# One more gate and up place in the expert weight ring, and the second block's held weights in two halves

### What is the reference?

```python
def swiglu(t, wg, wu, wd):
    return (jax.nn.silu(t @ wg) * (t @ wu)) @ wd      # 1024 -> 256 -> 1024

def moe_ffn(h, ...):                                   # routing as in the full text: top 8 of 64, sorted by expert
    ...
    def expert_block(args):
        tok, wb, e = args
        xb = t_pad[tok]
        yb = swiglu(xb, w_e_gate[e], w_e_up[e], w_e_down[e])
        return yb * wb[:, None]
    yb = lax.map(expert_block, ...)
    routed = jax.ops.segment_sum(yb.reshape(P, d), slot_tok, num_segments=T + 1)[:T]
    shared = swiglu(t, w_sh_gate, w_sh_up, w_sh_down)
    return (routed + shared)

x = x + ex(g_f) * rmsnorm(moe_ffn(hx, *moe_w), g_post_ffn[l])
```

### What was edited?

The ring gets a seventh place for gate and up (`NB = 7`). The room comes from `cur_g`, which is cut to half (four of the eight slices of k) and moved into `rows`, whose last gain row is stored to HBM and read back at the end. `cur_g` is filled twice in a pass: slices 0 to 3 as before, behind the gate and up products of the pass before; slices 4 to 7 during the pass, once TensorE has read slices 0 and 1 (2 and 3), and in VectorE's order behind the transpose of the next pass's rows and the index copy. Each filling is two copies of two slices, and TensorE waits for one at each even k. Two waits of the start are moved, and the final sums use other places of the ring.

```diff
-FIRST_KS = 3
+HELD_KS = KD // 2
-NB = 6
-ND = NB + 1
+NB = 7
+ND = 7
...
-            cur_g = wring[:, NB * EW:NB * EW + 2 * CW].rearrange("p (u k f) -> p u k f", u=2, k=KD)
+        cur_g = rows[:, 3072:5120].rearrange("p (u k f) -> p u k f", u=2, k=HELD_KS)
+        gain_row = xg0[:]
...
             load_down(NB - 1)
             sp.wait_ge(s_gu, NT)
+            load_gate_up(NB - 1)
+            arrived(NB - 2)
             load_gate_up(NB)
-            arrived(NB - 1)
             sp.wait_ge(s_dn, NT)
             load_down(ND)
             sp.wait_ge(s_tab, 1)
-            sp.wait_ge(s_gu, last_gate_up(ND - NB))
-            load_gate_up(ND)
...
             for t in range(NT):
                 if t == NT - 1:
-                    sp.wait_ge(s_gu, last_gate_up(NE - NB + 2))
+                    sp.wait_ge(s_gst, 16)
+                    sp.dma_start(gain_row, gain_kept.to_broadcast([P, D])).then_inc(s_grow[2], 16)
...
             def gate_up(p, q, w0):
-                pe.wait_ge(s_cgu, p * 2 + 1)
                 for k in range(KD):
-                    if k == FIRST_KS:
-                        pe.wait_ge(s_cgu, p * 2 + 2)
+                    if k % 2 == 0:
+                        pe.wait_ge(s_cgu, p * 4 + (k // 2 + 1))
                     for g in range(2):
...
-                                         xT[:, q, k, SUB * g:SUB * g + SUB], cur_g[:, :, k, :] if g else w[:, :, k, :],
+                                         xT[:, q, k, SUB * g:SUB * g + SUB],
+                                         cur_g[:, :, k % HELD_KS, :] if g else w[:, :, k, :],
                                          start=(k == 0), stop=(k == KD - 1))
+                    if k in (1, 3):
+                        last.then_inc(s_gur, 1)
...
             def copy_gate_up(e, w0):
...
-                for k0, k1 in ((0, FIRST_KS), (FIRST_KS, KD)):
-                    dve.tensor_copy(cur_g[:, :, k0:k1, :], w[:, :, k0:k1, :]).then_inc(s_cgu, 1)
+                for k in range(0, HELD_KS, 2):
+                    dve.tensor_copy(cur_g[:, :, k:k + 2, :], w[:, :, k:k + 2, :]).then_inc(s_cgu, 1)
+
+            def copy_later_gate_up(p, w0):
+                w = wring[:, bass.ds(w0, 2 * CW)].rearrange("p (u k f) -> p u k f", u=2, k=KD)
+                for k in range(0, HELD_KS, 2):
+                    dve.wait_ge(s_gur, p * 2 + (k // 2 + 1))
+                    dve.tensor_copy(cur_g[:, :, k:k + 2, :], w[:, :, HELD_KS + k:HELD_KS + k + 2, :]).then_inc(s_cgu, 1)
...
             with dve.Fori(0, last, 2) as i:
+                _, w0 = gate_up_weights(i)
                 for q in range(2):
+                    held = w0
                     e, w0 = gate_up_weights(i + (q + 1))
                     turn_block(1 - q, i * 32 + 64 * (q + 1))
                     gather_index(i + (q + 3), 1 - q)
+                    copy_later_gate_up(i + q, held)
                     gated(i + q, q, i + (q + NT + 1), i + (q + NT))
                     dve.wait_ge(s_gu, i + (q + NT + 1))
                     copy_gate_up(e, w0)
...
+            dve.wait_ge(s_grow[2], 32)
             finish(0)
```

More of the change, by code:

```diff
@@ L113, in constants, with build @@
     return c, rope
-def build(nc, a, hbuf, sums, out):
+def build(nc, a, hbuf, sums, gain_kept, out):
     with ExitStack() as ctx:
@@ L126, in build @@
         cst = sb("cst", [P, NCONST])
-        rows = sb("rows", [P, 4096])
+        rows = sb("rows", [P, 5120])
         vec = sb("vec", [P, 192])
@@ L136, in build @@
         xg0 = sb("xg0", [P, D])
-        brow = sb("brow", [P, E])
+        brow = rows[:, 4096:4096 + E]
         counts = sb("counts", [P, 5, E])
@@ L174, in build @@
         ctx_in = heads[:, 8192:10240].rearrange("p (c d) -> p c d", c=NC_)
-        xn = rows[:, :].rearrange("p (b k q) -> p b k q", b=4, k=KD)
+        xn = rows[:, 0:4096].rearrange("p (b k q) -> p b k q", b=4, k=KD)
         hxT = actT[:, 0:4096].rearrange("p (k t) -> p k t", k=KD)
@@ L199, in build @@
         headT = actT[:, 4096:5120].rearrange("p (b h q) -> p b h q", b=2, h=HEADS)
-        arow = rows[:, :].rearrange("p (r n) -> p r n", r=4)
+        arow = rows[:, 0:4096].rearrange("p (r n) -> p r n", r=4)
         w_r = strips[:, 0, :, 2 * P:4 * P].rearrange("p a (k e) -> p a k e", e=E)
@@ L235, in build @@
         parts = [[wring[:, c0:c0 + 2 * D] for c0 in halves]
-                 for halves in ((5 * EW, 5 * EW + 2 * D), (0, 2 * D), (2 * EW + 2 * CW, 3 * EW + 2 * CW), (EW, EW + 2 * D))]
+                 for halves in ((4 * EW, 4 * EW + 2 * D), (3 * EW, 3 * EW + 2 * D), (2 * EW, 2 * EW + 2 * D),
+                                (2 * EW + 2 * CW, 3 * EW + 2 * CW))]
         x1b = wring[:, 4 * EW + 2 * CW:4 * EW + 2 * CW + D].rearrange("p (t n) -> p t n", t=1)
@@ L277, in build @@
         s_cst = sem("identity_loaded")
-        s_rot = sem("rotation_loaded")
         s_small = sem("small_loaded")
@@ L299, in build @@
         s_wr = sem("router_loaded")
-        s_rb = sem("router_bias_loaded")
         s_wg = [sem(f"gate_up_loaded{i}") for i in range(NB)]
@@ L362, in build @@
         s_cgu = sem("gate_up_copied")
+        s_gur = sem("held_gate_up_read")
+        s_gst = sem("last_gain_row_stored")
         s_cdn = sem("down_copied")
         s_gt = [sem(f"gathered{i}") for i in range(2)]
-        s_x1b = sem("mixed_rows_loaded")
         s_xte = sem("block_transposed")
@@ L378, in build @@
         s_xgz = sem("second_block_cleared")
-        s_yin = [sem(f"sums_loaded{i}") for i in range(NT)]
+        s_yin = [sem(f"rows_of_tile_loaded{i}") for i in range(NT)]
         s_own = sem("owners_of_last_pairs")
@@ L391, in build @@
         block = ctx.enter_context(nc.Block())
-        NSMALL = 8
+        NSMALL = 9
         HALF_ROWS = (4, 6, 7, 9, 11, 12, 14, 16)
@@ L449, in _ @@
             sp.dma_start(w_r, a["w_router"][0].rearrange("(p a k) e -> p a k e", a=2, k=KD // 2)).then_inc(s_wr, 16)
-            sp.dma_start(brow[:], a["router_bias"].to_broadcast([P, E])).then_inc(s_rb, 16)
+            sp.dma_start(brow[:], a["router_bias"].to_broadcast([P, E])).then_inc(s_wr, 16)
             def load_gate_up(n):
@@ L486, in _ @@
             sp.wait_ge(s_adre, 8)
+            sp.dma_start(gain_kept, arow[0:1, 3]).then_inc(s_gst, 16)
             load(0)
@@ L512, in _ @@
             sp.wait_ge(s_sh_st[0], 16)
-            load_down(NB)
+            load_down(NB - 1)
             sp.wait_ge(s_gu, NT)
+            load_gate_up(NB - 1)
+            arrived(NB - 2)
             load_gate_up(NB)
-            arrived(NB - 1)
             sp.wait_ge(s_dn, NT)
@@ L543, in _ @@
                 if t == NT - 1:
-                    sp.wait_ge(s_gu, last_gate_up(NE - NB + 2))
+                    sp.wait_ge(s_gst, 16)
+                    sp.dma_start(gain_row, gain_kept.to_broadcast([P, D])).then_inc(s_grow[2], 16)
+                    sp.wait_ge(s_mixed[t], 16)
+                    sp.dma_start(x1b[:, t - ADDED, :], out[0, t * P:(t + 1) * P, :]).then_inc(s_yin[t], 16)
                 for h in range(2):
@@ L547, in _ @@
                       .then_inc(s_yin[t], 16)
-            for t in range(ADDED, NT):
-                sp.wait_ge(s_mixed[t], 16)
-                sp.dma_start(x1b[:, t - ADDED, :], out[0, t * P:(t + 1) * P, :]).then_inc(s_x1b, 16)
             for t in range(ADDED, NT):
@@ L560, in _ @@
             pool.wait_ge(s_ad2, 1)
-            pool.dma_start(rope[:], a["rope"]).then_inc(s_rot, 16)
+            pool.dma_start(rope[:], a["rope"]).then_inc(s_small, 16)
             pool.dma_start(cst[:, FIRST:], a["consts"][:, FIRST:]).then_inc(s_small, 16)
@@ L619, in _ @@
                 gather(p + 2, p, p + 2, p + 1)
-                scatter(p - 2, p, arow[:, 3], p + 1)
+                pool.wait_ge(s_sh_st[p + 1], 16)
+                scatter(p - 2, p, ysb[:, p], p + 1)
             for t in range(NT):
@@ L1140, in logits @@
                 if t == 0:
-                    pe.wait_ge(s_wr, 16)
+                    pe.wait_ge(s_wr, 32)
                 pe.wait_ge(s_hte0, t + 1)
@@ L1459, in _ @@
             cos, sin = rope[:, 0:T], rope[:, T:2 * T]
-            dve.wait_ge(s_rot, 16)
+            dve.wait_ge(s_small, 16 * NSMALL)
             def add_half_row(k):
@@ L1546, in route @@
                 if t == 0:
-                    dve.wait_ge(s_rb, 16)
+                    dve.wait_ge(s_wr, 32)
                 then(dve.tensor_scalar(tmp[:, t, :], ex[:, t, :], 1.0, None, ALU.add))
@@ L1794, in _ @@
             scatter_tables()
-            dve.wait_ge(s_gu, NT)
+            dve.wait_ge(s_gst, 16)
             copy_gate_up(*gate_up_weights(0))
@@ L1844, in add_sums @@
                 (p0, p1), (p2, p3) = ([h[:, 0:D], h[:, D:2 * D]] for h in parts[t])
-                dve.wait_ge(s_yin[t], 32)
+                dve.wait_ge(s_yin[t], 32 if t < ADDED else 48)
                 if t < 2:
@@ L1854, in _ @@
                 q = k % 2
+                _, w0 = gate_up_weights(more * 2 + (LEAST + k))
+                copy_later_gate_up(passes(k), w0)
```

(8 more changed lines are left out.)

### What does the profiler show before the change?

The page is one execution under the profiler, slowest core; times in us unless marked ns, Lnnn a source line. Parts: engine busy times, 40 slices in busy tenths (PEclk is TensorE's granted clock), DMA queues, the critical chain, the costliest instruction groups (busy, mean ns, idle before and its releaser), DMA issues.

```text
span 984.6 us, 14512 instructions
## 1 busy us (share of the span) xinstructions
PE 932.4 (95%) x4315; PEld 405.6 (41%) x4316; DVE 528.9 (54%) x765; ACT 325.7 (33%) x541; POOL 457.2 (46%) x342
## 2 busy tenths in 40 slices
PE   3899999999999999989999998998999999999995
PEld 1554444577555553333333333333333333333332
DVE  1336878788247874534545544453554554454447
ACT  4212221377334432331322322233132233233332
POOL 0311442000001127875677676776577777777411
PEclk9899999999999999999999999999999999999998
DMA  9965543150322978999996999999999999999996
GB/s 366 355 233 186 199 170 107 75 236 2 128 85 83 355 283 319 390 404 389 399 393 253 405 404 407 408 398 400 405 402 391 384 394 381 392 380 378 361 325 151
DMA packets 68448, 299.75 MB, mean 304 GB/s; under 512 B 20762, under 2 KB 22266, under 8 KB 39361
## 3 DMA queue, kind: packets, MB, share of 16 engines
q1 hardware_dynamic: 41522, 261.16, 65.9%
q0 software_dynamic: 25840, 36.05, 13.7%
q10 hardware_dynamic: 1056, 2.18, 0.6%
HBM read 284.85 MB, written 62.91 MB: 353 GB/s over the span
## 4 chain that ended last, share of the span: by engine, by line
PE 70%; DMA 22%; DVE 3%; SPq 2%; issue 1%; ACT 1%; DVEq 0%; ACTq 0%
PE psum L1278 24%; DMA wring<-in_w_e_down 16%; PE psum L1030 13%; PE psum L1290 12%; DMA wring<-in_w_e_up 3%; PE psum L1121 3%; DMA heads<-in_w_ada 3%; PE psum L1101 3%; PE psum L1092 2%; PE psum L1068 2%; PE psum L1240 2%; PE psum L1006 2%; PE psum L1384 1%; PE psum L1301 1%; PE psum L1263 1%
## 5 line engine op out<-in xcount | busy, mean ns | idle before, releaser
L1278 PE MATMUL psum<-wring,xres 128*64 (+1 forms) x1664 | 369.9, 597 | 14.1 <-DVE wring L1770 14.1
L587 POOL DMA_INDIRECT xg<-h_rows,gidx x208 | 263.2, 1265 | 99.0 <-issue 86.5
L1278 PEld LDWEIGHTS psum<-wring,xres 128*64 128x64 f32 x1664 | 119.6, 138 | 226.0 <-issue 226.0
L1290 PE MATMUL psum<-wring,rows 128*64 x416 | 187.1, 592 | 1.1 <-ACT rows L840 1.1
L1290 PE MATMUL psum<-rows 128*64 128x512 f32 x416 | 187.1, 592 | 0.0
L1806 DVE SCALAR_TENSOR_TENSOR rows<-rows,slot_w,psum 128x256 f32<-128x256 f32 x52 | 25.0, 480 | 216.6 <-ACT rows L901 216.6
L1770 DVE COPY wring<-wring 128x1536 f32 x104 | 123.7, 1232 | 20.4 <-SPq L469 19.0
L1774 DVE STREAM_TRANSPOSE xres<-xg 128x1024 f32<-128x1024 f32 x52 | 107.0, 2059 | 40.4 <-issue 21.2
L840 ACT COPY rows<-wring 128x1024 f32 x104 | 103.6, 1046 | 8.0 <-PE psum L1290 7.2
L1290 PEld LDWEIGHTS psum<-wring,rows 128*64 128x64 f32 x416 | 56.8, 137 | 119.1 <-issue 119.1
L897 ACT COPY xres<-psum 128x1024 f32<-128x1024 f32 x51 | 51.6, 1012 | 150.9 <-PE psum L1290 150.9
(11 more groups left out here) (279 smaller groups left out, 918.0 us busy)
## 6 DMA issues: line engine op xcount, KB each, us to landing
wring<-in_w_e_gate SPq DMA_DIRECT2D x64, 1024.0 KB, 10.0
wring<-in_w_e_up SPq DMA_DIRECT2D x64, 1024.0 KB, 14.3
wring<-in_w_e_down SPq DMA_DIRECT2D x64, 1024.0 KB, 16.4
ring<-in_w_ada SPq DMA_DIRECT2D x20, 1024.0 KB, 4.8
wring<-expert_sums SPq DMA_DIRECT2D x8, 1024.0 KB, 13.0
ring<-in_w_in SPq DMA_DIRECT2D x3, 2048.0 KB, 26.1
heads<-in_w_ada SPq DMA_DIRECT2D x4, 1024.0 KB, 23.1
ring<-in_w_out SPq DMA_DIRECT2D x1, 4096.0 KB, 12.9
```

What stands on the lines that cost most here:

```text
L587: pool.indirect_dma_start(xg[q][:, 256 * s:256 * s + 256], None, hrows, bass.IndirectOffsetOnAxis(gidx[:, q, s:s + 1].bitcast(U32), 0), bo ...
L1278: last = pe.matmul(pp[2][SUB * g:SUB * g + SUB, 512 * q:512 * q + 2 * F] .rearrange("p (u f) -> p u f", u=2), xT[:, q, k, SUB * g:SUB * g ...
L1290: last = pe.matmul(pp[q][SUB * g:SUB * g + SUB, 512 * m:512 * m + 512], hTb[:, j, SUB * g:SUB * g + SUB], cur_d[:, j, 512 * m:512 * m + 51 ...
```

### What were the times without the change?

| what | value |
|---|---|
| median of 3 runs | 983.29 us (980.07 to 983.81) |
| the profiled execution | 986.41 us, span 984.6 us |
| TensorE busy | 932.4 us, 95% of the span |
| VectorE / ScalarE / GpSimd busy | 528.9 / 325.7 / 457.2 us |
| HBM over the span | 353 GB/s |
| expert passes | about 375 to 953 us |

### Did it help?

Run time went up by 4.5%.

| | kernel before | changed kernel |
|---|---|---|
| median | 983.2 us (980.06 to 983.81, 5 runs) | 1026.09 us (1024.88 to 1027.88, 5 runs) |
| ratio of the two, 95% interval | | 1.0451 (1.0429 to 1.0473) |
| profiled execution, span | 986.41 us, 984.6 us | 1026.18 us, 1024.0 us |
| first gate and up products begin | 375.58 us | 376.36 us |
| those of the last pass but one, of the last pass | 933.21, 942.61 us | 969.66, 979.07 us |

The change made the kernel 42.9 us slower. The table places the difference of the two spans, 39.4 us: 0.8 us by the first products, 35.7 us between them and the last pass but one (593.3 against 557.6 us), and 2.9 us behind the opening of the last pass (44.9 against 42.0 us).

What follows compares the result with a forecast made beforehand. In the expert passes TensorE (10.74 us a pass) and the weight transfers were taken to run close together, with the added copy on TensorE's path. Sum: 983 + 52 - 18 + 1 = 1018 us, range 1003 to 1036.

Steps and rivals of the forecast that it cites:

- The stall at k 4, +52 us: Expert passes: TensorE waits for VectorE's copy of the later held weights, 1.0 us in each of 52 passes, +52 us.
- The seventh place, -18 us: Expert passes: two megabytes more under way remove TensorE's waits for late weights and the slow products after two, about 18 us.
- The end, +1 us: New tail of the kernel: reading the gain row back may cost 1 us.
- The way to the other side: Transpose right behind the hidden rows, DMA the true limit: stall a few tenths, about 975 us; chance of faster 0.05.

### Why was the prediction right, and which term was credited to the wrong part?

The main cause: in the changed kernel VectorE copies the later half of the second block's gate and up weights behind the transpose of the next pass's rows, and TensorE stands at k 4 (the fifth of eight slices of its sum, the first that needs this half) until that copy is through. With these copies moved ahead of the transpose, and nothing else changed, the kernel took 974.85 us instead of 1026.09. The order of two steps on an engine that is busy only 53% of the span is worth 51 us.

**Direction and sum.** 1018 us was forecast, 1026.09 measured, within the range of 1003 to 1036.

**The stall at k 4, +52 us: right in its mechanism, and in its sum partly by luck.** Forecast was 1.0 us in each of 52 passes, from the opening of a pass, the transpose (2.07 us), the index copy and a copy of 0.7 us. In the trace the delays sum to 51.7 us: 0.5 us in one pass, 1.6 to 1.7 in the next. The two kinds were not told apart: the transpose was expected 0.4 us sooner in every second pass, but one more register load at the head of the loop made its idle stretch 1.53 us in the other passes, where it had been 0.80. The prediction named this load and gave it no number of its own. Moving it behind the issue of the transpose brought 17.2 us back, and the delays were then 0.5 and 0.9 us. So the chain as it was reckoned gives some 0.7 us a pass, and the load without a price makes up the rest. The Trainium skill, in "Perfetto Trace Analysis", section "DVE / Act Engine Instruction", has the sequencer ready for the next instruction as soon as it has pushed one into the engine's queue; the trace agrees, as with the load behind the transpose the idle stretch is 0.80 us and the copies still follow the transpose at once.

**The seventh place, -18 us: the amount was right, its cause was not.** This is the step that failed. In the kernel before, the waits for late weights and the slower products behind them made the passes 17.4 us longer than at 10.74 us each, and in the changed kernel this is gone. The prediction let two effects add up: slower passes (+52), and a place more that removes these waits (-18). But passes a tenth longer also give the transfers a tenth more time, and that alone removes the waits. With the later copies behind the transpose and six places for gate and up the kernel took 1021.41 us and no long wait was left; the place was not worth 18 us there, and with it the time was 4.7 us longer. Only at the old speed of 10.74 us a pass, with the later copies ahead of the transpose, is the place worth something: 986.24 us with six, 974.85 with seven, 11.4 us.

**What the place costs at the start.** From the same instruction of the routing on VectorE (the sum of 128x256 numbers ahead of the row indices) to the opening of the second pass the traces show 24.1, 21.7 and 27.4 us in the three kernels with seven places, and 20.1, 20.3 and 19.8 us in the three with six. With seven, VectorE waits 8.7, 5.1 and 9.1 us for the gathered rows of its first two transposes, with six 5.7, 4.8 and 3.1 us. The additional 2 MB are issued at 364.86 us in the changed kernel, the first of these gathers at 361.6 us. That this load is what slows the gather was not tested by itself.

**The end, +1 us: too small.** From the opening of the last pass to the end it took 44.9 us instead of 42.0. The final sums wait 4.5 us for their rows from HBM, where it was 0.7 us before; the gain row and the mixed rows are now read ahead of the last of them. All five kernels with this end take 44.9 to 46.1 us from there, with six or seven places and with either order of the copies, so neither of these makes the difference; the new reads were not tested by themselves.

**What is left of the 8 us.** Of the difference of spans, 39.4 us, the terms were forecast at 35: 1.7 us of the 4.4 lie in the passes, 1.9 at the end, 0.8 at the start. The difference of the medians is 3.5 us larger, and 3.2 of these are the profiled execution of the kernel before, which at 986.41 us was above its median.

**Two readings.** The prediction put all 14.1 us of TensorE's waits down to late weights; it is 13.1 us in three waits, and the other 1.0 us has other causes. It called the slice of 517 to 541 us the only one of the passes in which the DMA engines stand below nine tenths; the slice of 369 to 394 us stands at 8. Neither moves the sum by more than 1 us.

**The way to the other side.** It was said that with the transpose earlier the stall would shrink to tenths and the lead would give about 975 us. Taking the transpose out from in front of the copies gave 974.85 us, by another route. That the number is met is luck in part: the place was worth 11.4 us and not 18, and the rest of the change cost 4.5 us.

### What carries over to other kernels?

A copy that an engine makes inside a pass must be placed in that engine's program by when its reader needs it: compute "due at" and "through at" from one ordinary pass, including the idle stretches at the head of the loop, before splitting a copy in two. Where a change slows a pass and deepens the buffering at once, do not credit the buffering with the waits that vanish; run the change without it. See whether a register load can stand behind the issue of a long instruction and not in front of it; in this loop that was worth 17.2 us.

### What did the runs show of the hardware that was not expected?

One more register load with its address arithmetic at the head of VectorE's loop delayed the next instruction by 0.73 us (1.53 against 0.80), about as much as one copy of 128x1024 numbers (0.69 us); the same load behind a transpose of 2.06 us cost nothing that shows.

The clock granted to TensorE did not go by the length of a wait alone. In the kernel before, waits of 4.7 and 5.0 us, at 443 and 690 us, were followed by products of 9.30 and 8.53 us, where an ordinary pass has 6.87; from 443.46 to 447 us the granted clock was 0.50, the level of 1.2 GHz. A wait of 3.4 us at 599 us left it at 1.00, the level of 2.4 GHz. With the copies ahead of the transpose and seven places, a wait of only 2.7 us was followed by products of 8.78 us and a granted clock of 0.59 and 0.56 from 677 to 681 us. In the changed kernel 48 waits of up to 2.0 us left it at 1.00 in each stretch of 40 us between 400 and 960 us.
